# Second expert table: a quarter of the products is summed by VectorE from rows fetched by index

## The edit

For token block 1, columns 1024 to 2047 of the second table are no longer multiplied. VectorE writes the table row, the weight and the position of the activation of each of the block's 128 slots to HBM; the first-table stage stores all activations to HBM; in the second-table stage POOL brings the slots back, fetches each slot's 128 activations (one a token) and, slot by slot, the 128 half rows of 1024 elements that the tokens chose, by indirect DMAs. Five half rows per token can be held. VectorE multiplies each with its token's coefficient and adds it to a sum in two PSUM banks, one slot at a time at fixed places between expert blocks 14 and 124. Room for the rows comes from a ring of 4 instead of 16 expert blocks of split activations. The loads of grid weights, of the residual and of the last norm's gain move from POOL to the SP queue, and the last norm does token block 1 first.

```diff
+def rows_added_at(block):
+    return [j for j in range(SPARSE) if ROWS_FROM + j * (ROWS_UNTIL - ROWS_FROM) // SPARSE == block]
...
+FETCHED = 1024
+ROWS_HELD = 5
+C_RING = 4
+SPARSE = HEADS * TOPK
+ROWS_FROM, ROWS_UNTIL = 14, 124
...
+V_BANK = ((0, 1, 4, 2), (3, 5, 6, 7))
...
+        act_grid = nc.dram_tensor("act_grid", (P * N_KEYS * N_KEYS, 1), F32).ap()
+        act_rows = act_grid.rearrange("(p e) a -> p (e a)", p=P)
+        slot_spill = nc.dram_tensor("slot_spill", (P, 3 * SPARSE), F32).ap()
+        v_halves = v_tab.rearrange("l e (h n) -> (l e h) n", h=2)
...
+        rows_hi = nc.alloc_sbuf_tensor_at("rows_hi", [P, 3, FETCHED], F32, offset=acts_base + 4 * C_RING * T)
+        rows_lo = nc.alloc_sbuf_tensor_at("rows_lo", [P, 2, FETCHED], F32, offset=acts_base + 4 * (KB + C_RING) * T)
+        slots = nc.alloc_sbuf_tensor_at("slots", [P, 5, SPARSE], F32, offset=acts_base + 4 * (KB + C_RING) * T + 8 * FETCHED)
...
+        SLOT_WEIGHT, SLOT_ACT_AT, SLOT_ROW_AT, SLOT_ACT, SLOT_COEF = range(5)
+        fetched_sum = ps[:, 6:8, :]
+        def v_bank(tb, c):
+            return bank(V_BANK[tb][c])
...
+                def keep_acts(i):
+                    sp.wait_ge(s_gelu, i * 2 + (2 * U_TURNS * layer + 2))
+                    dst = act_rows[:, 512 * i:512 * (i + 1)] if isinstance(i, int) else act_rows[:, bass.ds(i * 512, 512)]
+                    src = stage[:, :]
+                    if isinstance(i, int) and i == SHUFFLED:
+                        dst = dst.rearrange("p (a q e) -> p q a e", a=QUADS, q=4)
+                        for q in range(4):
+                            sp.dma_start(dst[:, q], src[:, P * q:P * (q + 1)].rearrange("p (a e) -> p a e", a=QUADS)
+                                         ).then_inc(s_act_grid, 16)
+                    else:
+                        sp.dma_start(dst, src).then_inc(s_act_grid, 16)
...
+                def weights(c):
+                    sp.wait_ge(s_weighted, U_TURNS * layer + c - 1)
+                    rows = grid[c * CHUNK * P:(c + 1) * CHUNK * P].rearrange("(q p t) a -> p q (t a)", q=4, p=P)
+                    sp.dma_start(gb[:, c % 2, :].rearrange("p (q t) -> p q t", q=4), rows).then_inc(s_gb[c % 2], 16)
...
-                def weights(c, k):
-                    pool.wait_ge(s_used, vbase + 8 * (c - 2) + k)
-                    if k == 0:
-                        pool.wait_ge(s_weighted, U_TURNS * layer + c - 1)
-                    dst, src = gb_piece(c, c % 2, k)
-                    pool.dma_start(dst, src).then_inc(s_gb[c % 2], 16)
...
+                pool.wait_ge(s_slots_out, 32 * (layer + 1))
+                pool.wait_ge(s_used, SLAB0["vt", layer])
+                pool.dma_start(slots[:, 0:3, :].rearrange("p w j -> p (w j)"), slot_spill).then_inc(s_slots_in, 16)
+                pool.wait_ge(s_slots_in, 16 * (layer + 1))
+                pool.wait_ge(s_act_grid, 16 * ACT_STORES * (layer + 1))
+                def slot_act(j):
+                    h = j // TOPK
+                    if j % TOPK == 0 and (h >= 2 or layer):
+                        pool.wait_ge(s_slot_act[h % 2], 16 * TOPK * (h // 2 + HEADS // 2 * layer))
+                    pool.indirect_dma_start(
+                        slot_words(SLOT_ACT)[:, j:j + 1], None, act_grid,
+                        bass.IndirectOffsetOnAxis(ap=slot_words(SLOT_ACT_AT, U32)[:, j:j + 1], axis=0),
+                    ).then_inc(s_slot_act[h % 2], 16)
+                def row(j):
+                    if j >= ROWS_HELD:
+                        pool.wait_ge(s_row_added, SPARSE * layer + j - ROWS_HELD + 1)
+                    pool.indirect_dma_start(
+                        fetched(j), None, v_halves,
+                        bass.IndirectOffsetOnAxis(ap=slot_words(SLOT_ROW_AT, U32)[:, j:j + 1], axis=0),
+                    ).then_inc(s_row[j % ROWS_HELD], 16)
+                for j in range(TOPK):
+                    slot_act(j)
+                for j in range(SPARSE):
+                    row(j)
+                    if j + TOPK < SPARSE:
+                        slot_act(j + TOPK)
...
+                def b_slots():
+                    def words(a):
+                        return a.rearrange("p (h k) -> p h k", k=TOPK)
+                    at_grid = idx[:, 1::2, :]
+                    expert, weight = stdv[:, 0:SPARSE], stdv[:, SPARSE:2 * SPARSE]
+                    act_at, row_at = rstd[:, 0:SPARSE], rstd[:, SPARSE:2 * SPARSE]
+                    chain(dve.tensor_scalar(words(expert.bitcast(U32)), at_grid, 8, None, ALU.logical_shift_right))
+                    chain(dve.tensor_scalar(weight.bitcast(U32), expert.bitcast(U32), 5, 3, ALU.logical_shift_right, ALU.bitwise_and))
+                    chain(dve.tensor_scalar(act_at.bitcast(U32), expert.bitcast(U32), 7, 3, ALU.logical_shift_right, ALU.bitwise_and))
+                    chain(dve.tensor_tensor(weight, weight.bitcast(U32), act_at.bitcast(U32), ALU.subtract))
+                    chain(dve.scalar_tensor_tensor(out=weight, in0=weight, scalar=96.0, in1=expert.bitcast(U32),
+                                                   op0=ALU.mult, op1=ALU.add))
+                    chain(dve.tensor_scalar(act_at.bitcast(U32), weight, trow[:, 0:1], None, ALU.add))
+                    chain(dve.tensor_scalar(row_at.bitcast(U32), expert.bitcast(U32), 2.0, float(2 * N_KEYS * N_KEYS * layer + 1),
+                                            ALU.mult, ALU.add))
+                    dve.tensor_copy(words(weight), cv[:, 1::2, :]).then_inc(s_b_slots, 1)
...
+                def coefs(h):
+                    part = slice(TOPK * h, TOPK * (h + 1))
+                    dve.wait_ge(s_slot_act[h % 2], 16 * TOPK * (h // 2 + 1 + HEADS // 2 * layer))
+                    chain(dve.tensor_tensor(slot_words(SLOT_COEF)[:, part], slot_words(SLOT_ACT)[:, part],
+                                            slot_words(SLOT_WEIGHT)[:, part], ALU.mult))
+                def add_row(j):
+                    if j % TOPK == 0:
+                        coefs(j // TOPK)
+                    row = fetched(j).rearrange("p (n d) -> p n d", n=2)
+                    coef = slot_words(SLOT_COEF)[:, j:j + 1]
+                    dve.wait_ge(s_row[j % ROWS_HELD], 16 * (j // ROWS_HELD + 1 + layer * len(range(j % ROWS_HELD, SPARSE, ROWS_HELD))))
+                    if j == 0:
+                        dve.tensor_scalar(fetched_sum, row, coef, None, ALU.mult).then_inc(s_row_added, 1)
+                    else:
+                        dve.wait_ge(s_row_added, SPARSE * layer + j)
+                        dve.scalar_tensor_tensor(out=fetched_sum, in0=row, scalar=coef, in1=fetched_sum,
+                                                 op0=ALU.mult, op1=ALU.add).then_inc(s_row_added, 1)
...
+                        for j in rows_added_at(V_TURN * i + q):
+                            add_row(j)
...
-                PIECES_OF = [(tb, n) for tb in range(TB) for n in range(2)]
+                PIECES_OF = ([(tb, n) for tb in range(TB) for n in range(2)], [(0, n) for n in range(2)])
                 def v_slab(s, half, buf, slab, block=None):
                     if block is not None:
                         pe.wait_ge(s_chi, block)
                     pe.wait_ge(s_hi, slab)
-                    for tb, n in PIECES_OF:
+                    for tb, n in PIECES_OF[half]:
                         v_term(act_hi_t, w_hi, s, half, buf, tb, n)
                     if block is not None:
                         pe.wait_ge(s_clo, block)
-                    for tb, n in PIECES_OF:
+                    for tb, n in PIECES_OF[half]:
                         v_term(act_lo_t, w_hi, s, half, buf, tb, n)
                     pe.wait_ge(s_lo, slab)
-                    for tb, n in PIECES_OF:
+                    for tb, n in PIECES_OF[half]:
                         ins = v_term(act_hi_t, w_lo, s, half, buf, tb, n)
                     ins.then_inc(s_used, 1)
...
                 for s in range(8 - HELD, 8):
                     pe.wait_ge(s_lo, v0 + 2 * N_KEYS - 8 + s + 1)
-                    for tb, n in ((0, 0), (0, 1), (1, 0)):
-                        ins = v_piece(s, 1, V_TURN - 4 + s % 4, tb, n)
-                        if s == 7:
-                            ins.then_inc(s_ypart, 1)
+                    ins = v_piece(s, 1, s % 4, 0, 0)
+                ins.then_inc(s_ypart, 1)
                 for s in range(8 - HELD, 8):
-                    v_piece(s, 1, V_TURN - 4 + s % 4, 1, 1).then_inc(s_used, 1)
+                    v_piece(s, 1, s % 4, 0, 1).then_inc(s_used, 1)
```

More of the change, by code:

```diff
@@ L194, in decoder_kernel @@
         tcol = sb("tcol", [P, TB])
+        trow = sb("trow", [P, 1])
         above = sb("above", [P, QUADS])
@@ L293, in decoder_kernel @@
         s_mix = S("s_mix")
+        s_act_grid = S("s_act_grid")
+        s_b_slots = S("s_b_slots")
+        s_slots_out = S("s_slots_out")
+        s_slots_in = S("s_slots_in")
+        s_slot_act = [S(f"s_slot_act{b}") for b in range(2)]
```

(72 more changed lines are left out.)

79 lines of the change are left out of this document (48 added, 31 removed).

## What the kernel has to compute

```python
def peer_ffn(h, w_q, sub_keys, u_tab, v_tab):
...
        g = jax.nn.softmax(cv, axis=-1)
        u = jnp.take(u_tab, eid, axis=0)
        a = jnp.einsum('td,thkd->thk', xb, u).astype(f32)
        coef = (g * jax.nn.gelu(a, approximate=False)).astype(xb.dtype)
        vv = jnp.take(v_tab, eid, axis=0)
        return jnp.einsum('thk,thkd->td', coef, vv)
```

## Baseline

| quantity | before |
|---|---|
| median of 3 runs | 3773.08 us (3771.44 to 3774.31) |
| span of the profiled execution | 3768.5 us |
| TensorE (PE) busy | 3741.4 us, 99% |
| VectorE (DVE) busy | 2328.4 us, 62% |
| ScalarE (ACT) busy | 1736.9 us, 46% |
| GpSimd (POOL) busy | 1422.7 us, 38% |
| DMA moved | 806.97 MB, mean 214 GB/s |

### Its profile

The page is one execution under the profiler, slowest core; times in us unless marked ns, Lnnn a source line. Parts: engine busy times, 40 slices in busy tenths (PEclk is TensorE's granted clock), DMA queues, the critical chain, the costliest instruction groups (busy, mean ns, idle before and its releaser), DMA issues.

```text
span 3768.5 us, 55580 instructions
## 1 busy us (share of the span) xinstructions
PE 3741.4 (99%) x18832; PEld 3178.1 (84%) x18832; DVE 2328.4 (62%) x3255; ACT 1736.9 (46%) x2120; POOL 1422.7 (38%) x1175
## 2 busy tenths in 40 slices
PE   8999999999999999999999999999999999999999
PEld 8988988888888888888899889888888888888887
DVE  4565777776555555555565657677875555555555
ACT  4354444444444444444454544444444444444444
POOL 2020188888811222222121000688888402222220
PEclk9999999999999999999999999999999999999999
DMA  6676799999976666666576656899999876666665
GB/s 217 204 218 196 213 213 216 215 215 216 215 226 223 221 220 222 219 220 222 181 236 207 214 177 184 200 216 217 216 217 215 225 222 219 222 222 225 227 220 193
DMA packets 373583, 806.97 MB, mean 214 GB/s; under 512 B 121072, under 2 KB 184752, under 8 KB 373088
## 3 DMA queue, kind: packets, MB, share of 16 engines
q1 hardware_dynamic: 279376, 758.34, 66.3%
q0 software_dynamic: 94096, 47.26, 8.8%
HBM read 732.76 MB, written 40.11 MB: 205 GB/s over the span
## 4 chain that ended last, share of the span: by engine, by line
PE 96%; DMA 2%; ACT 1%; DVE 1%; POOL 0%; issue 0%; SPq 0%; DVEq 0%; ACTq 0%
PE ps L2198 37%; PE ps L2147 36%; PE ps L1818 4%; PE ps L1823 4%; PE ps L1827 4%; PE ps L1904 4%; PE ps L1839 2%; PE ps L1845 1%; DMA w_raw<-in_u 1%; DMA w_raw<-in_dense 1%; PE ps L1891 1%; PE ps L2050 0%; PE ps L2134 0%; POOL big L595 0%; ACT w_hi L752 0%
## 5 line engine op out<-in xcount | busy, mean ns | idle before, releaser
L1229 DVE TENSOR_TENSOR w_lo<-w_raw,w_hi 128x1024 fp32r<-128x1024 f32 x1312 | 1634.3, 1247 | 1368.4 <-ACT w_hi L752 1363.9
L752 ACT ACTIVATE w_hi<-w_raw 128x1024 fp32r<-128x1024 f32 x1312 | 1390.5, 1061 | 1856.9 <-DMA w_raw<-in_v_tab 760.4
L688 POOL DMA_INDIRECT weight_grid<-cv,idx x512 | 1004.1, 1961 | 260.1 <-issue 161.0
L706 POOL DMA_DIRECT2D gb<-weight_grid x480 | 257.5, 537 | 1200.0 <-PE ps L2198 1024.5
L2147 PE MATMUL ps<-w_hi,act_hi_t 128*128 128x512 f32 x2048 | 572.4, 391 | 1.4 <-ACT stage L1134 1.2
L2147 PE MATMUL ps<-w_hi,act_lo_t 128*128 128x512 f32 x2048 | 568.6, 389 | 0.0
L2147 PE MATMUL ps<-w_lo,act_hi_t 128*128 128x512 f32 x2048 | 568.4, 389 | 0.0
L2198 PE MATMUL ps<-w_hi,act_hi_t 128*128 128x512 f32 x2048 | 552.6, 389 | 0.0
L2198 PE MATMUL ps<-w_lo,act_hi_t 128*128 128x512 f32 x2048 | 552.3, 389 | 0.0
L2198 PE MATMUL ps<-w_hi,act_lo_t 128*128 128x512 f32 x2048 | 552.2, 389 | 0.0
L2147 PEld LDWEIGHTS ps<-w_hi,act_hi_t 128*128 128x128 f32 x2048 | 381.3, 188 | 90.5 <-ACT stage L1134 12.8
(11 more groups left out here) (235 smaller groups left out, 2237.1 us busy)
## 6 DMA issues: line engine op xcount, KB each, us to landing
w_raw<-in_u SPq DMA_DIRECT2D x512, 512.0 KB
w_raw<-in_v_tab SPq DMA_DIRECT2D x512, 512.0 KB
w_raw<-in_dense SPq DMA_DIRECT2D x288, 512.0 KB
weight_grid<-gb SPq DMA_DIRECT2D x64, 512.0 KB, 5.3
gb<-weight_grid POOLq DMA_DIRECT2D x512, 64.0 KB, 3.9
big<-big SPq DMA_DIRECT2D x960, 32.0 KB
weight_grid<-cv,idx POOLq DMA_INDIRECT x512
x_spill<-big POOLq DMA_DIRECT2D x16, 256.0 KB, 4.8
```

Source lines behind the costliest of these rows:

```text
L688: pool.indirect_dma_start(grid, bass.IndirectOffsetOnAxis(ap=idx[:, n, k:k + 1], axis=0), cv[:, n, k:k + 1], None, compute_op=ALU.add).the ...
L706: pool.dma_start(dst, src).then_inc(s_gb[c % 2], 16)
L752: act.activation(w_hi[:, slot, :], w_raw[:, slot, :], ACT.Copy).then_inc(s_hi, 1)
L1229: dve.tensor_tensor(w_lo[:, slot, :], w_raw[:, slot, :], w_hi[:, slot, :].bitcast(F32), ALU.subtract).then_inc(s_lo, 1)
```

## A guess before measuring

Four engines nearly level, waiting on POOL's indices and slab loads, were to bound a second-table stage at 630 us, 67 less; two layers: 3773 - 2 x 67 = 3639, put at 3640 us, 8 in 10 between 3575 and 3755.

## On the chip

The edit cost 2.7% of the run time.

The kernel takes 3873.99 us (3872.54 to 3875.52), against 3772.26 us of the kernel before beside it: a ratio of 1.027, 95% interval 1.0256 to 1.0285. It is 102 us slower, and the range of the prediction ended at 3755.

What follows compares the result with a forecast made beforehand.

Steps and rivals of the forecast that it cites:

- TensorE is the bound before: Second-table stage: TensorE busy for all of 697 us before; with 768 of 3072 matmuls dropped it needs 521 us.
- VectorE gets 160 us more: Second-table stage: 128 sums over 1024 elements at 1.25 us each add 160 us to VectorE's 394, 555 in all.
- POOL's 256 gathers take 581 us: Second-table stage: 256 indirect DMAs at 1.96 us plus 0.31 of issue each take POOL 581 us, after the first table.
- POOL's indices: Second-table stage: expected, with the slab loads, to be what is waited for in a stage of 630 us.
- the slab loads: Second-table stage: expected, with POOL's indices, to be what is waited for in a stage of 630 us.
- 219 MB take 526 us: Second-table stage: 152 MB plus 67 MB of fetches at 416 GB/s take 526 us, plus the 4-byte gathers.
- The sum, 630 us a stage: Second-table stage: four engines ending within 60 us of each other, their waits adding up, give 630 us, 67 less.
- The rival that was named: DMA engines move at most 325 GB/s: 219 MB take 674 us, a stage some 730, kernel 3840 us; slower given 0.17.
- The forecast that the activations' stores in the first-table stages cost nothing: First-table stage: the stores of the activations, 8 MB a layer, fit beside its loads.

## Review

### Why the prediction was wrong

The main cause: the change takes matmuls from TensorE and pays with 67 MB of row fetches a stage, and these make the slabs of the table land later. A slab passes through one of four slots: it is loaded, ScalarE makes its high part, VectorE its low part, TensorE multiplies, and only then is the slot's next load issued. The turning time of these slots then sets the stage. From the load's issue to the slab's high part it took 6.32 us in place of 3.71; with the rest of the slot's cycle that is 11.9 us for four slabs, 2.98 us a slab in place of 2.72. With all but five rows' fetches of a layer left out, and the sums kept, the kernel took 3703 us in place of 3874, and the slab reached its high part in 4.67 us; with the matmuls put back and the fetches kept it took 3872. So leaving out the matmuls gains nothing where the fetches run. Without the fetches what is left of the change, sums included, is 67 us faster than the kernel before (3770 to 3703), not the 2 x 176 us by which TensorE's need was to fall.

What the prediction said, step by step:

- TensorE is the bound before, at 2.72 us a slab, and needs 521 us after. Right for before, and the matmuls did go (2313 of 3081 records). But TensorE was no longer the bound once they were gone: it stood waiting in the stage, and was busy for 614 us and not 521. Part of that difference is the lower granted clock (0.96), at most some 30 us by an estimate below.
- VectorE gets 160 us more, 555 in all. Right: 128 sums of 1.28 us, 542 us busy. But their cost is not hidden by VectorE's idle time, since a slab's low part can stand behind a sum in VectorE's order: with the sums cut to 32 of 1024 columns the kernel took 3799 us, 75 less, and the low part started 1.20 us after the high part in place of 1.71.
- POOL's 256 gathers take 581 us. Mis-sized: they cost 1.3 us each in place of 1.96, and POOL, busy for 336 us, waited on VectorE for free rows. The prediction named POOL's indices as one of two things to be waited for; no wait of VectorE's sums for a row shows in the waits of layer 0's stage. The other, the slab loads, was named rightly and not sized.
- 219 MB take 526 us at the 416 GB/s that the loads reach with nothing before them. This step gave a rate where a delay was needed. The first loads of the kernel, from which the rate was taken, find all slots free and no row fetches beside them; in the stage each slot's next load is issued only when TensorE has used the slab, and it lands among row fetches. The stage moved 294 GB/s, and the same bytes at 311 with the sums cut. POOL's row fetches held up the loads of SP, the engine that issues the slabs: a 128 KB load landed in 8.7 us with them and in 5.4 without. The Trainium skill, "DMA: Bandwidth & Descriptors", section "SWDGE vs HWDGE vs iDMA", says that the queues of software and hardware descriptors stand side by side in each DMA engine and are served in turn. The two landing times fit that; no run here shows in what order the queues were served.
- The sum, 630 us a stage: this is the step that failed. It put four engines' busy times side by side, the largest 581 us, and added 49 us for all their waits without working out one of them; it had no term for slabs that land later. What set the stage was not an engine's busy time but the way of one slab through its slot, divided by the four slots: 747 and 748 us. Two of its parts could be had from the trace of before: 3.7 us to the high part and 1.1 to the low part. The third, from the low part to the slot's next load, was hidden there behind TensorE and took some 4 us in the runs. An estimate made afterwards: 8.8 us for one turn, that is for four slabs, 2.2 a slab, or 563 us a stage if the slabs came as fast as before; with the 2.6 us more that the change's slabs took to their high part (6.32 - 3.71), 11.4 us, or 730. Two runs show that this chain sets the pace: making the activations' parts ahead of the slab's, with no work or byte changed, took 45 us off the kernel, and 51 us off the one with five rows fetched a layer.
- The rival that was named, 730 us a stage and 3840 us, because the DMA engines move no more than 325 GB/s: its time was near, 747 and 748 us and 3874, but that is in part luck. The traffic matters through the landing of each slab; the DMA engines were not at a limit, since another order on ScalarE and VectorE, or shorter sums, let the same bytes through in less time.

The forecast that the activations' stores in the first-table stages cost nothing held: the second-table stages account for 101 of the 102 us.

A second, smaller part is the grid weights' load on the queue of the slabs: 512 KB in one piece in front of the ring's next loads. With this load cut in four and spread over the turn of eight slabs, the kernel took 3832 us, 41 less. What its move from POOL's queue to this one cost as a whole was not tried. The parts need not add up, since each changes the landings of the others.

What stays open: a ring of more slots, which by this chain should shorten the stage, was not tried. How the landing's increase divides between the bytes of the rows and the number of fetches was not tried either. Without the row fetches the slabs still needed 4.67 us to their high part and not 3.71; whether the weights' load or the gathers of single words keep them back is not shown. The part of the lower granted clock is bounded, not measured. It cannot be the main cause of what the fetches cost: without them the clock rose only from 0.96 to 0.98 in layer 0's stage, which grew shorter by 90 us.

### What to carry to other kernels

Before taking work from the engine that bounds a stage, work out the next bound not only from busy times but from each buffer ring: load, conversion, use and release of one slot, divided by the slots, with a landing time taken under traffic like that of the change. Here work moved from TensorE to the DMA queues delayed the very loads that feed TensorE. A bulk load in front of a tightly timed ring on the same queue (41 us here), or side work in front of a ring's step on an engine (75 us here), can cost time even where the queue and the engine are idle in between.

### What the hardware showed that was not expected

With waits between its matmuls TensorE's granted clock fell from 1.00 to 0.96 and 0.97 in the stages. The records of the line in the kernel after (xcount, ns min/median/max) show it in the longest matmul, twice the median; the longest of the same product in the kernel before took 476 ns:

```profile
L2344 PE MATMUL ps<-w_hi,act_hi_t x1536: 387/390/797, 1137.2 to 3860.9; 128*128 128x512 f32 x192
```

One such place in the timeline, behind a wait of TensorE of 3.41 us, has four matmuls in 1.77 us, where four took 1.07 us before it:

```profile
1603.97 1.07 PE L2344 MATMUL ps<-w_lo,act_hi_t 128*128 128x512 f32 x4
...
1609.82 1.19 PE L2344 MATMUL ps<-w_hi,act_hi_t 128*128 128x512 f32 x4 [3.41 <-ACT act_hi_t L1269]
...
1611.03 1.77 PE L2344 MATMUL ps<-w_hi,act_lo_t 128*128 128x512 f32 x4
```

With the clock at one of two levels, 1.2 and 2.4 GHz, a mean of 0.96 puts about 8% of layer 0's stage, some 60 of 747 us, at the lower one. By this estimate the lower clock cost TensorE at most some 30 us in that stage. What it cost the kernel can't be told apart from the waits: with the matmuls put back the clock was 1.00 and the kernel's time the same.

An indirect gather cost POOL 1.3 us in the mean, whether a row of 4 KB or a word of 4 bytes is fetched for each partition (1313 and 1279 ns). That is less than the 1.96 us of the scatter that adds the weights to the grid in the kernel before.
